# The last layer norm's variance with tokens on partitions

### Which function is being tuned?

```python
def _layer_norm(x, g, b):
    xf = x.astype(jnp.float32)
    mu = jnp.mean(xf, axis=-1, keepdims=True)
    var = jnp.mean(jnp.square(xf - mu), axis=-1, keepdims=True)
    y = (xf - mu) * lax.rsqrt(var + LN_EPS) * g.astype(jnp.float32) + b.astype(jnp.float32)
    return y.astype(x.dtype)
...
    h = _layer_norm(DEEPNORM_ALPHA * x + mix, ln1_g, ln1_b)
    up = h @ w_up
    up_ext = jnp.concatenate([ffn_prev, up], axis=1)
    upc = _causal_dwconv(up_ext, ffn_dw_w, ffn_dw_b)
    f = (jax.nn.silu(upc[..., :D_FF]) * upc[..., D_FF:]) @ w_down
    ple = jax.nn.sigmoid(h @ w_pg + b_pg) * (p @ w_pe)
    y = _layer_norm(DEEPNORM_ALPHA * h + f + ple, ln2_g, ln2_b)
```

### What was edited?

The variance of the last norm is computed with tokens on partitions. Squares (and, for the mean that is left, block 7 itself) become the stationary tiles, 128 tokens at a time in three tiles (the third overlaps the second), and one column of the constant matrix the moving operand: three columns of sums come out. Square of the mean, subtraction, root and reciprocal work on 128x3. ScalarE scales the identity matrix by each column into `spread`, and a product with a matrix of ones brings the inverse to all partitions. The wide mean is still computed, for the centring. GpSimd centres the last two pairs instead of three and sets the ones earlier in the kernel; VectorE centres the first two pairs.

```diff
+TOKEN_VAR_BANK, TOKEN_MEAN_BANK = 6, 7
+TOKENS = (0, P, FW - P)
...
+                if n == PANEL_OF[NUM["up", 8]]:
+                    pool.wait_ge(var_done, 1)
+                    pool.memset(mean4[:], 1.0).then_inc(ones_set, 1)
...
-            centre_rest(2, res, FW, SQUARES2, PIECES[1:])
+            centre_rest(2, res, FW, SQUARES2, PIECES[2:])
...
+            def by_token(bank, rows, first, last):
+
+                for n, t in enumerate(TOKENS):
+                    mm = pe.matmul(ps[:, bank, n:n + 1], rows[:, t:t + P], mean8[:, 0:1], start=first and n == 0, stop=last and n == len(TOKENS) - 1)
+                return mm
...
-                        pe.matmul(ps[:, VAR2_BANK, 0:FW], mean8[:], sq[:, EARLY2 - 1, 0:FW], start=True, stop=False)
+                        by_token(TOKEN_VAR_BANK, sq[:, EARLY2 - 1, 0:FW], True, False)
...
             for k in (0, 1):
-                pe.matmul(ps[:, VAR2_BANK, 0:FW], mean8[:], sq[:, k, 0:FW], start=False, stop=False)
+                by_token(TOKEN_VAR_BANK, sq[:, k, 0:FW], False, False)
             pe.wait_ge(down_done, KB)
+            by_token(TOKEN_MEAN_BANK, res[:, KB - 1, :], True, True).then_inc(token_mean_done, 1)
             pe.matmul(ps[:, MEAN2_BANK, 0:FW], mean8[:], res[:, KB - 1, :], start=True, stop=True).then_inc(mean_done, 1)
             pe.wait_ge(sq_done, SQUARES2)
-            pe.matmul(ps[:, VAR2_BANK, 0:FW], mean8[:], sq[:, KB - 1, 0:FW], start=False, stop=True).then_inc(var_done, 1)
+            by_token(TOKEN_VAR_BANK, sq[:, KB - 1, 0:FW], False, True).then_inc(var_done, 1)
+            pe.wait_ge(ones_set, 1)
+            pe.wait_ge(spread_done, 1)
+            pe.matmul(ps[:, VAR2_BANK, 0:FW], mean4[:], spread[:], start=True, stop=True).then_inc(inv_done, 1)
...
-            take_left(2, FW, MEAN2_BANK)
+            act.wait_ge(token_mean_done, 1)
+            act.activation(token_left_sq[:], ps[:, TOKEN_MEAN_BANK, 0:len(TOKENS)], ACT.Square).then_inc(left_sq_done, 1)
+            act.wait_ge(mean_done, 5)
+            act.copy(left[:, 0:FW], ps[:, MEAN2_BANK, 0:FW]).then_inc(left_done, 1)
             act.wait_ge(var_whole, 2)
-            std = ps[:, VAR2_BANK, 0:FW]
-            act.activation(std, std, ACT.Sqrt, bias=eps[:, 0:1]).then_inc(std_done, 1)
+            act.activation(token_std[:], token_var[:], ACT.Sqrt, bias=eps[:, 0:1]).then_inc(std_done, 1)
+            act.wait_ge(token_inv_done, 1)
+            for n, t in enumerate(TOKENS):
+                cols = slice(n * P, min(n * P + P, FW))
+                ins = act.activation(spread[:, cols], ident[:, cols.start - t:cols.stop - t], ACT.Copy, scale=token_inv[:, n:n + 1])
+            ins.then_inc(spread_done, 1)
...
             std = ps[:, VAR2_BANK, 0:FW]
-            root(2, res, FW, std, SQUARES2 - 1, mean)
+            dve.wait_ge(left_sq_done, 2)
+            dve.wait_ge(var_done, 3)
+            dve.tensor_tensor(token_var[:], ps[:, TOKEN_VAR_BANK, 0:len(TOKENS)], token_left_sq[:], ALU.subtract).then_inc(var_whole, 1)
+            dve.wait_ge(std_done, 3)
+            dve.reciprocal(token_inv[:], token_std[:]).then_inc(token_inv_done, 1)
+            dve.wait_ge(left_done, 2)
+            centre(res, PIECES[0:2], mean, FW)
+            dve.wait_ge(inv_done, 1)
...
             for n, b in enumerate(PIECES):
                 z = res[:, b, :]
-                if n:
-                    dve.wait_ge(pool_centred, 2 + n)
+                if n > 1:
+                    dve.wait_ge(pool_centred, 1 + n)
                 else:
-                    dve.wait_ge(centred, CENTRED2 + 1)
+                    dve.wait_ge(centred, CENTRED2 + n + 1)
                 dve.tensor_tensor(z, z, over(std, 2, FW), ALU.mult).then_inc(scaled, 1)
```

More of the change, by code:

```diff
@@ L235, in build @@
     assert DIAG_MOST * P <= KB * QW
+    spread = place("spread", [FW], offset=-(-(diag_base + 8 * QW) // 32) * 32)
     mix_hi = place("mix_hi", [KB, QW], F32R)
@@ L299, in build @@
     eps = place("eps", [1])
+    token_left_sq, token_var, token_std, token_inv = (
+        place(name, [len(TOKENS)]) for name in ("token_left_sq", "token_var", "token_std", "token_inv"))
     spare = place("spare", [1])
@@ L330, in build @@
     conv_sq_summed = sem("conv_sq_summed")
+    token_mean_done, token_inv_done, spread_done, inv_done, ones_set = (
+        sem(n) for n in ("token_mean_done", "token_inv_done", "spread_done", "inv_done", "ones_set"))
     sq_summed, left_sq_done, left_done, var_whole, pool_centred = (sem(n) for n in ("sq_summed", "left_sq_done", "left_done", "var_whole", "pool_centred"))
```

### What does the profiler show before the change?

The page is one execution under the profiler, slowest core; times in us unless marked ns, Lnnn a source line. Parts: engine busy times, 40 slices in busy tenths (PEclk is TensorE's granted clock), DMA queues, the critical chain, the costliest instruction groups (busy, mean ns, idle before and its releaser), DMA issues.

```text
span 346.3 us, 6677 instructions; the slowest of 8 cores (344.1 to 346.3 us)
## 1 busy us (share of the span) xinstructions
PE 328.2 (95%) x2588; PEld 321.7 (93%) x2588; DVE 210.7 (61%) x480; ACT 202.0 (58%) x362; POOL 262.6 (76%) x157
## 2 busy tenths in 40 slices
PE   8889999996999999999999999999999999999980
PEld 7789999875999999999999999999999999999970
DVE  1679999875566948686687777775485201111066
ACT  3645775478747976766576776766664243345043
POOL 1097999998288858897798999898887888988003
PEclk9999999998999999999999999999999999999996
DMA  6958685025436437675656666656656556654003
GB/s 161 295 191 251 173 301 160 3 64 179 123 96 197 139 118 203 215 189 184 193 169 197 207 204 194 191 195 193 186 167 187 161 172 179 201 186 129 0 0 124
DMA packets 19166, 57.81 MB, mean 167 GB/s; under 512 B 3008, under 2 KB 4544, under 8 KB 19136
## 3 DMA queue, kind: packets, MB, share of 16 engines
q1 hardware_dynamic: 19136, 57.40, 54.6%
HBM read 55.77 MB, written 1.72 MB: 166 GB/s over the span
## 4 chain that ended last, share of the span: by engine, by line
PE 72%; POOL 12%; issue 6%; DMA 5%; DVE 3%; SPq 1%; ACT 1%; DVEq 0%; POOLq 0%; ACTq 0%
PE ps L579 23%; PE ps L580 23%; PE ps L581 23%; POOL w_lo L481 7%; DMA w_raw<-in_panels 5%; POOL pacc L563 2%; POOL smp_prod L525 1%; DVE res L1571 1%; POOL smp_prod L516 1%; ACT w_hi L898 1%; SPq L436 1%; SPq L393 1%; DVE h_raw L1332 1%; POOL x_lo L554 1%; DVE ps L1297 1%
## 5 line engine op out<-in xcount | busy, mean ns | idle before, releaser
L481 POOL TENSOR_TENSOR w_lo<-w_raw,w_hi 128x1024 fp32r<-128x1024 f32 (+1 forms) x98 | 230.7, 2366 | 60.4 <-ACT w_hi L898 59.2
L898 ACT CAST w_hi<-w_raw 128x1024 fp32r<-128x1024 f32 (+2 forms) x102 | 103.2, 1015 | 80.4 <-DMA w_raw<-in_panels 64.8
L579 PE MATMUL ps<-h_hi,w_hi 128*128 128x264 f32 (+1 forms) x416 | 118.0, 284 | 0.0
L581 PE MATMUL ps<-h_hi,w_lo 128*128 128x264 f32 (+1 forms) x416 | 117.9, 283 | 0.0
L580 PE MATMUL ps<-h_lo,w_hi 128*128 128x264 f32 (+1 forms) x416 | 117.8, 283 | 0.0
L580 PEld LDWEIGHTS ps<-h_lo,w_hi 128*128 128x128 f32 x416 | 78.5, 189 | 0.0
L579 PEld LDWEIGHTS ps<-h_hi,w_hi 128*128 128x128 f32 x416 | 78.3, 188 | 0.0
L581 PEld LDWEIGHTS ps<-h_hi,w_lo 128*128 128x128 f32 x416 | 78.0, 188 | 0.0
L579 PE MATMUL ps<-f_hi,w_hi 128*128 128x262 f32 x176 | 50.4, 287 | 0.0
L581 PE MATMUL ps<-f_hi,w_lo 128*128 128x262 f32 x176 | 50.0, 284 | 0.0
L580 PE MATMUL ps<-f_lo,w_hi 128*128 128x262 f32 x176 | 49.9, 284 | 0.0
(11 more groups left out here) (201 smaller groups left out, 517.7 us busy)
## 6 DMA issues: line engine op xcount, KB each, us to landing
w_raw<-in_panels SPq DMA_DIRECT2D x90, 512.0 KB, 4.4
w_raw<-in_panels SPq DMA_DIRECT2D x8, 384.0 KB, 4.2
x_raw<-in_x SPq DMA_DIRECT2D x4, 320.0 KB, 7.9
out_y<-res SPq DMA_DIRECT2D x4, 262.0 KB, 2.5
w_raw<-in_panels SPq DMA_DIRECT2D x4, 256.0 KB, 7.9
diag<-in_diag SPq DMA_DIRECT2D x2, 512.0 KB, 7.1
x_far<-in_x_far SPq DMA_DIRECT2D x1, 384.0 KB, 4.6
diag_more<-in_diag SPq DMA_DIRECT2D x1, 384.0 KB, 4.8
```

Of the source, the lines that this page charges most:

```text
L481: pool.tensor_tensor(w_lo[:, n % WS, c], w_raw[:, n % RS, c], w_hi[:, n % WS, c].bitcast(F32), ALU.subtract).then_inc(w_lo_done, 1)
L579: pe.matmul(out, w_hi[:, sl, c], hi, start=first, stop=False)
L581: return pe.matmul(out, w_lo[:, sl, c], hi, start=False, stop=last)
L898: act.copy(w_hi[:, n % WS, c], w_raw[:, n % RS, c]).then_inc(w_hi_done, 1)
```

### How long did it take before?

| | before |
| --- | --- |
| median of three runs | 350.0 us (348.43, 350.0, 362.35) |
| profiled execution | 348.37 us |
| its span, slowest core | 346.3 us (cores 344.1 to 346.3) |
| granted TensorE clock, by core | 0.983 to 0.989 |
| TensorE busy with products | 328.2 us, 95% |
| GpSimd busy | 262.6 us, 76% |
| VectorE busy | 210.7 us, 61% |
| ScalarE busy | 202.0 us, 58% |

### What happened to the run time?

The edit cost 0.71% of the run time.

| | before | with the change |
| --- | --- | --- |
| median | 348.72 us (13 runs) | 351.5 us (13 runs) |
| ratio to before, 95% interval | 1 | 1.0071 [1.0049, 1.0093] |
| profiled execution | 348.37 us | 352.18 us |
| its span, slowest core | 346.3 us | 350.1 us |
| granted TensorE clock, by core | 0.983 to 0.989 | 0.973 to 0.987 |

The ratio says some 2.5 us (0.0071 x 348.72), between 1.7 and 3.2. The chain that ended last with the change, on core 4, answers to the earlier trace rows; columns: start us, us, what.

What follows compares the result with a forecast made beforehand. TensorE's back-to-back products pace the kernel to about 334.8 us, then a serial tail; 1.0 us added to the sums less 0.5 saved puts the first scaling about 0.5 us later; predicted 349.9 us, range 347.9 to 351.8.

Steps and rivals of the forecast that it cites:

- Place: Behind the last product: only the serial tail to the first scaling at 339.45 us changes; scalings and stores stay.
- Price of the sums: TensorE: five sets by token, six passes each, cost 1.8 us more at 0.12 a pass, or 0.3; middle 1.0.
- the lower end: TensorE sums by token: if six passes cost only 0.4 us, they take 0.3 us more than before.
- the set for the mean: TensorE: a new set of six passes for the mean, 0.73 us if 0.12 a pass is the floor.
- Saving behind the sums: End of sums to first scaling: short steps, spreading and five hand-overs take about 2.4 us for 2.88, 0.5 saved.
- The root on three columns: Tail behind the sums: replaces the wide root, about 0.20 us.
- ScalarE's three tiles together: Tail behind the short reciprocal: three tiles of at most 128x128, no more than 0.35 us each, about 0.85 together.
- the reciprocal: Tail behind the sums: on three columns about 0.18 us, in place of the 1.74 us wide one.
- Centring: Before the first scaling: one more pair, moved from GpSimd to VectorE, fits beside the tiles and the product.
- Sum: Way to the first scaling: 1.0 us added on TensorE, 0.5 saved behind the sums, about 0.5 us later.
- The number: Whole kernel: 349.9 us, range 347.9 to 351.8, chance 0.95 of staying within 2%.

### Why the forecast of no change was wrong

The kernel got 0.71% slower (interval 0.49 to 0.93%), some 2.5 us in 349, because the sums by token take longer on TensorE than the wide sums and because TensorE's granted clock then falls to 1.2 GHz while the tail still needs it. The sums by token alone, with the wide root and reciprocal left as they were, already made the kernel 0.86% slower (interval 0.53 to 1.19%). The short root and the spreading alone, behind wide sums, left it where it was (ratio 0.9994, interval 0.9978 to 1.0011).

Counted from VectorE's last addition of a block to the first scaling, mean of eight cores, the tail took 4.63 us before and 6.70 with the change. The 2.07 us between them are, from the traces:

| part | us | from |
| --- | --- | --- |
| longer sums, at full clock | +1.24 | 3.08 to the subtraction on three cores, 1.84 before |
| clock at 1.2 GHz within the sums and the wide mean among them | +0.60 | mean 3.68, less 3.08 |
| short root and spreading, at full clock | -0.31 | 4.32 with the spreading alone, 4.63 before |
| clock at 1.2 GHz in the product with ones | +0.54 | 3.02 from subtraction to scaling, 2.48 with the spreading alone |

Another 0.22 us lies ahead of this stretch, where one set of sums stands between the long products: from the start of the product ahead of it to that of the second behind it TensorE took 0.91 us, and 0.69 with the wide sum.

- **Place.** That only the serial tail behind the last product would move, and the scalings behind it would not, was right: from the first scaling to the last affine it is 3.5 us before and after.
- **Price of the sums.** The forecast gave the five sets by token 0.3 to 1.8 us more than the wide sums (its own figures make the lower end 0.2) and took 1.0 from the middle, for no reason but that it is the middle. That term was too small: at full clock the four sets behind the last long product cost 1.24 us more and the one between the long products 0.22, 1.46 together. The first three sets behind the last long product took 1.90 us on a core at full clock, 0.106 us for each of 18 passes, a new 128x128 tile for one column. A wide sum needed two passes and 0.44 us; a set needs six and some 0.6, and the set for the mean is one more. The Trainium skill, "TensorE: Matmul & The Clock Gate", section "LDWEIGHTS (loading the stationary operand)", puts a load at the number of its columns over 1.2, in ns, by estimate 107 ns for 128 columns. This trace agrees at full clock, with its 106 ns for a pass; at a granted clock of 0.50 a pass took 0.18 us (six in 1.09). With 64 columns in place of one, 18 passes at full clock took 1.95 us, so it is the tile that sets the pace there and not the column.
- **Saving behind the sums.** 2.4 us was forecast for what took 2.88 from the end of the sums to the first scaling, 0.5 saved. With the wide sums kept it measured 2.48 against 2.79, counted from the subtraction: 0.31 saved. The root on three columns took 0.30 us where 0.20 was put in; ScalarE's three tiles together (0.89 against 0.85) and the reciprocal (0.18) were priced well.
- **The step that was missing: the clock.** The forecast priced every product at the rate of the stretch with long products. Before, TensorE was done 1.75 us after the last addition began, and its clock fell 4.0 to 6.1 us after it, so the fall cost nothing. With the change the clock fell after 1.3 to 4.5 us, on five of eight cores while the sums by token were still running, and on all eight ahead of the product with ones, which took 1.23 us and not 0.69. On the other three cores the fall came no earlier than before (after 4.2 to 4.5 us); there the longer sums had put the product with ones behind it, at 4.85 us instead of the 3.60 with wide sums. That the fall is what costs was shown by giving TensorE more to do: with 64 columns in each product of the sums and eight products behind them that nobody reads, the clock stayed at 1.00 for at least 7.4 us from the last addition, and the first scaling came after 5.62 us on every core instead of 6.09 to 7.51; that kernel was 0.45% slower than before (interval 0.24 to 0.67%). The Trainium skill, "TensorE: Matmul & The Clock Gate", "Part 1: The HAM clock gate", says that the throttled state is the default and that activity releases it. The traces go with that: in the kernel before the clock fell to 0.50 with TensorE idle, and with the wider products and the eight behind them it stayed at 1.00; among the one-column products it fell to 0.50 on five cores although TensorE had no gap.
- **Centring.** The pair of blocks moved to VectorE was to fit beside ScalarE's tiles and the product with ones, and it did: VectorE stood idle for 1.1 us ahead of the first scaling.
- **Sum.** Full-clock terms alone give 1.24 + 0.22 - 0.31 = 1.15 us later, where the forecast had 0.5. The clock adds 1.14 us in the mean, so it is about half of the loss; the slowest core decides, and on core 4 of the profiled execution the way to the first scaling was 2.88 us longer (7.51 against 4.63).
- **The number.** That 351.5 us lies inside the forecast's range of 347.9 to 351.8 is luck: 2.5 us on the 350.0 us known before would have been 352.5, and over thirteen runs the time before was 348.72. Nor does the forecast's 349.9 us follow from its sum, since 350.0 and 0.5 more is 350.5.

What stays open is how much of the clock's cost the wider sums would spare without the eight products behind them.

### What carries over to other kernels?

Turning a sum over partitions round, so that its data become the stationary tile, trades columns for tile loads: price it by tiles and passes (here 0.106 us each at full clock, 0.18 at 1.2 GHz) and not by the columns that come out. Where a serial tail hands work back to TensorE after its long products, read the granted clock stretch by stretch and price that product at the clock that it will have by then. A short way through three engines saved only 0.31 us of a 4.63 us tail, so a detour ahead of it of more than that loses.

### Not expected of the hardware

- Five cores' clock fell to 0.50 while TensorE still worked without a gap: on core 4 PE was busy for all of 335.90 to 338.20 us, with six-pass sets and a wide product, and the granted clock was 0.65 and then 0.50.
- More work made the tail shorter: with 63 unused columns per product and eight unused products the way to the first scaling was 1.08 us shorter in the mean (5.62 against 6.70).
- ScalarE's root on three columns took 0.30 us, and the wide one on 262 columns had taken 0.45.
